# Sparse attention in a two-layer decoder trunk: probabilities left unscaled, and the attended values multiplied by inverse sums that TensorE turns into place

## The chip, the cores and the metric

The kernel runs on one core of a Trainium2 chip. The metric is the device time of one execution in microseconds (us), the median of the runs shown. TensorE is called PE below (PEld is its weight load), VectorE DVE, ScalarE ACT, GpSimd POOL; SP issues most of the DMAs.

## What is computed

Two layers of a decoder trunk over 1024 tokens of width 1024. Each layer mixes two head groups, then attends to 256 memory tokens, then runs a gated MLP with a short causal convolution. The change touches head group A only, the sparse attention. Cut to that, the reference is:

```python
_, sel = lax.top_k(score, n_sel)                    # 256 keys for each query
logits = einsum('bqhd,bqkd->bqhk', qa_b, k_sel) * A_HEAD_DIM ** -0.5
logits = where(valid[:, :, None, :], logits, -inf)
p = jax.nn.softmax(logits, axis=-1)
return einsum('bqhk,bqkd->bqhd', p, v_sel)          # 8 heads of 64, one shared key/value head
...
h = h + mixed @ w_out[l]                            # mixed: group A beside group B
```

## The kernel before, in words

Everything is float32. One TensorE matmul product of two such numbers is made of three, with operands split into a high and a low part (`xs_hi` and `xs_lo`, `w_hi` and `w_lo`; the loop is `project`, line 2371).

The sparse attention of a layer (the A stage) does not gather keys. The scores of the indexer have been turned into a mask (`score`, large where a key is refused), and attention runs over all keys up to the diagonal. The work is cut into 8 blocks of 128 queries, taken from the last (`qb` = 7, 1024 keys) to the first (`qb` = 0, 128 keys), and each block into two groups `g` of 4 heads. A block with a group is a unit; units are numbered `v` = 0 to 15 in this text, so unit 8 is block 3, group 0, with 512 keys. Each unit goes through these steps:

- **SA** (4 of them, one for each head): PE multiplies queries and keys into a PSUM bank pair (lines 2447 and 2448). DVE adds the mask and finds the row's extreme in one instruction, into `p_a` (line 2025); ACT takes the exponential in place and sums each row into `sma` (line 1361).
- Scaling: DVE inverts each sum, one column for each head, into `rca` (`normalise`, line 1998). POOL multiplies heads 0, 1 and 2 of the unit by it (`normalise_probabilities`, line 1066), DVE head 3 (`scale_probabilities`, line 2004).
- **TA**: PE turns `p_a` in pieces of 128 by 128 (line 2564), after the semaphores `pa_pool` and `pa_dve` have said that the unit is scaled. ACT, and for the last pieces of a unit with `qb` of 3 or more DVE, copy the turned pieces to `pt_a` (`evacuate_ta`, line 700).
- **VA** (once for a block, both groups): PE multiplies by the values `va` (line 2571); the result has features of two heads on its 128 partitions and the queries of four such pairs along its 512 columns. ACT copies it into `mixed` (line 1377).

The order of the A stage is written by hand in `a_events`, and PE, DVE and ACT each walk through that list. For unit `v` it holds: the projections of the memory tokens that are placed there (`KV` jobs, 8 matmuls each, line 2406, copied by DVE at line 1951), SA 0 to 2 of unit `v`, then in odd units from 3 on the VA of the block that was finished two units back, the first TA of unit `v-1`, SA 3 of unit `v`, and the other TAs of unit `v-1`. The selection of keys for the next block (`selection`, lines 1931 to 1943) is DVE work put between the SAs.

PSUM has four buffers (`ps`, each [128, 1024]). Jobs take them in turn (`claim`), so a job waits until the job four places ahead of it has been read (`drained`).

At the end of the stage ACT writes `xs_hi` of the group B rows (k = 5, 6, 7, line 1380) while block 1 is being finished, and of the other rows after VA of block 0 has been read (line 1383). DVE then writes `xs_lo` (line 2057), and the output projection reads both in the order 5, 6, 7, 4, 0, 1, 2, 3.

```python
if prev:                                  # DVE, after each SA
    normalise(*prev)
    if prev[1] >= N_POOL:
        scale_probabilities(*prev)
prev = (v, i)
...
wait_drained(act, ("VA", 0))              # ACT, end of the stage
for k in OUT_ORDER[3:]:
    A(xs_hi[:, k, :], mixed[:, k, :], ACT.Copy).then_inc(xhi_done, 1)
```

Of the kernel before, what the change touches and what calls it, by code (L numbers as in the profile page):

```python
# [253 lines left out]
N_POOL = 3  # L254
# [8 lines left out]
def program(nc, x, mem, pos, cols, gfin, w_in, w_out, w_q, w_kv, w_o, w_gu, w_dn, ident_in, vecs_in, cmask_in, h_spill, qk_spill, v_spill, cs_spill, act_spill, xm_spill, kv_spill, rows_sum, cols_sum, out):  # L263
# [3 lines left out]
    with ctx:  # L267
# [152 lines left out]
        mxa, nba, sma, rca = (cst(n, [P, 2, 4]) for n in ("mxa", "nba", "sma", "rca"))  # L420
        qs, nqs = cst("qs", [P, NB]), cst("nqs", [P, NB])
# [13 lines left out]
        def sem(name):  # L435
# [12 lines left out]
         rstd_ready, exa_done, pa_pool, pa_dve, root_done, lam_step, ms_done, memn_done, out_read, nbm_ready, pm_ready,  # L448
# [4 lines left out]
             "exb_done", "xm_done", "kvhi_done", "kvlo_done", "qmhi_done", "pthi_done", "rcolm_ready", "sum_pool", "xm_out", "ab_ready", "rca_ready", "rstd_ready", "exa_done", "pa_pool", "pa_dve", "root_done", "lam_step", "ms_done",  # L453
# [29 lines left out]
            pa_pool: 2 * N_POOL * NB, pa_dve: 2 * (4 - N_POOL) * NB, rca_ready: 8 * NB, root_done: 1, out_read: KC - 1, nbm_ready: 8, pm_ready: 8,  # L483
# [25 lines left out]
        def bank(job):  # L509
            return ps[J[name(job)] % SETS]  # L510
# [493 lines left out]
        def _(pool):  # L1004
# [55 lines left out]
            def normalise_probabilities():  # L1060

                for v, (qb, g) in enumerate(a_units()):
                    n = (qb + 1) * P
                    for i in range(N_POOL):
                        after(pool, rca_ready, 4 * v + i + 1)
                        nc.gpsimd.tensor_scalar(p_a[:, g, i, 0:n], p_a[:, g, i, 0:n], rca[:, v % 2, i:i + 1], None, ALU.mult).then_inc(pa_pool, 1)  # L1066

            split_lo(0)
            for l in range(DEPTH):
                now["layer"] = l  # L1070
                for n in range(1, U + 1):
                    if n == DOWN:
                        first_sum(0)
                        first_sum(1)
                        gate_up(0)
                        for f in range(1, NF - 1):
                            scale_up(f)
                            gate_up(f)
                        scale_up(NF - 1)
                        gate_up(NF - 1)  # L1080
                        down_differences()
                    split_lo(l * U + n)
                    if n == N_PROJ:
# [3 lines left out]
                        normalise_probabilities()  # L1087
                    if OM <= n < OM + KC:
                        sum_weights(n - OM)
# [3 lines left out]
        def _(act):  # L1093
# [149 lines left out]
            for l in range(DEPTH):  # L1243
# [111 lines left out]
                for ev in a_events():  # L1355
# [240 lines left out]
        def _(dve):  # L1596
# [137 lines left out]
            for l in range(DEPTH):  # L1734
# [257 lines left out]
                def normalise(v, i):  # L1992
                    qb, g = units[v]
                    n = (qb + 1) * P
                    after(dve, exa_done, 4 * v + i + 1)
                    if v >= 2 and i < N_POOL:
                        after(dve, pa_pool, N_POOL * (v - 2) + i + 1)
                    V.reciprocal(rca[:, v % 2, i:i + 1], sma[:, v % 2, i:i + 1]).then_inc(rca_ready, 1)  # L1998

                def scale_probabilities(v, i):  # L2000
                    qb, g = units[v]
                    n = (qb + 1) * P
                    after(dve, rca_ready, 4 * v + i + 1)
                    V.tensor_scalar(p_a[:, g, i, 0:n], p_a[:, g, i, 0:n], rca[:, v % 2, i:i + 1], None, ALU.mult).then_inc(pa_dve, 1)
# [8 lines left out]
                prev = None  # L2013
                for ev in a_events():
                    v = units.index((ev[1], ev[2])) if ev[0] in ("SA", "TA") else None
                    if ev[0] == "SA":
# [25 lines left out]
                    elif ev[0] == "KV":  # L2042
                        if prev:
                            normalise(*prev)
                            if prev[1] >= N_POOL:
                                scale_probabilities(*prev)
                            prev = None
                        keep_memory(ev[1])
                    if ev == ("SA",) + units[-1] + (3,):
                        normalise(*prev)  # L2050
                        scale_probabilities(*prev)
                        prev = None
# [289 lines left out]
        def _(pe):  # L2342
# [114 lines left out]
            for l in range(DEPTH):  # L2457
# [80 lines left out]
                for ev in a_events():  # L2538
# [18 lines left out]
                    elif ev[0] == "TA":  # L2557
                        _, qb, g, k0 = ev
                        after(pe, pa_pool, N_POOL * units.index((qb, g)) + N_POOL)
                        after(pe, pa_dve, (4 - N_POOL) * (units.index((qb, g)) + 1))  # L2560
# [4 lines left out]
                    elif ev[0] == "VA":  # L2565
                        qb = ev[1]
                        for k in range(qb + 1):
                            for g in range(2):
                                if k % 2 == 0:
                                    wait_drained(pe, ("TA", qb, g, k))  # L2570
                                ins = M(dst[DH * g:DH * g + DH, 0:HALF], va[:, k, :], pt_a[:, 1 - g, k, :], start=(k == 0), stop=(k == qb))  # L2571
# [164 lines left out]
```

## Time and profile before

| what | value |
|---|---|
| median of 3 runs | 3101.27 us (3100.66 to 3103.73) |
| the profiled execution, its own time | 3104.94 us |
| its span in the trace | 3103.1 us |
| PE busy | 2973.9 us, 96% of the span |
| DVE busy | 2199.9 us, 71% |
| ACT busy | 1489.6 us, 48% |
| POOL busy | 707.9 us, 23% |
| A stage of the first layer, by the span's clock | 431 to 587 us |
| A stage of the second layer | 1955 to 2109 us |

The profile's page gives busy time, not usefulness: an engine can be busy with work that nobody is waiting for, and idle time of an engine that is not the bound costs nothing. In the rows of a timeline the first number is the start in us from the span's start, the second how long the instruction (or the merged run of xN instructions) took; in brackets stands how long the engine had been idle and what ended that.

### The profile page before, as it was taken

The numbers are of one execution on the slowest core, as the hardware profiler recorded it, in microseconds if no ns is written. First come the engines' busy times: TensorE is split into PE (matmuls) and PEld (weight loads), VectorE is DVE, ScalarE is ACT, GpSimd is POOL, SyncE is SP. The second block draws the span as 40 slices with busy tenths as digits, with TensorE's granted clock in tenths as the row PEclk, the third lists the DMA queues.
The fourth block names the chain that finished last, engine by engine and source line by source line (L and its number), as shares of the span: only waits on it lengthen the run. The fifth ranks groups of instructions, "written<-read, shape, count | busy, mean of one in ns | idle before, by whom it ended". The sixth has DMA issues, their size and how long they took to land.

```text
span 3103.1 us, 40403 instructions
## 1 busy us (share of the span) xinstructions
PE 2973.9 (96%) x14940; PEld 2467.0 (79%) x14940; DVE 2199.9 (71%) x3602; ACT 1489.6 (48%) x2549; POOL 707.9 (23%) x390
## 2 busy tenths in 40 slices
PE   7998889999999999999999989899999999999998
PEld 6788886788887888888777978768888788888877
DVE  6677887442559989888547788763443899999783
ACT  5368866432444333344324788663332533334442
POOL 1122026322131222211221310462213222222021
PEclk9999999999999999999999999999999999999999
DMA  6553750433242222264354477204325222224542
GB/s 223 165 153 118 150 124 18 136 115 95 63 109 71 88 87 82 82 217 143 106 139 120 130 176 146 64 26 144 127 60 120 71 82 82 82 82 145 171 133 75
DMA packets 314050, 350.32 MB, mean 113 GB/s; under 512 B 21872, under 2 KB 244592, under 8 KB 313344
## 3 DMA queue, kind: packets, MB, share of 16 engines
q1 hardware_dynamic: 298912, 314.20, 34.8%
q0 software_dynamic: 6656, 16.78, 2.9%
q10 hardware_dynamic: 8288, 16.78, 1.6%
q8 instruction: 120, 1.97, 0.3%
q14 instruction: 74, 0.61, 0.1%
HBM read 270.04 MB, written 111.21 MB: 123 GB/s over the span
## 4 chain that ended last, share of the span: by engine, by line
PE 74%; DVE 11%; ACT 8%; issue 3%; DMA 2%; SPq 1%; POOL 0%; DVEq 0%; ACTq 0%; POOLq 0%
PE ps L2371 29%; PE ps L2649 8%; PE ps L2647 8%; PE ps L2648 8%; ACT above L1203 4%; PE ps L2661 3%; PE ps L2662 3%; PE ps L2663 3%; PE ps L2406 2%; PE ps L2571 2%; PE ps L2513 1%; PE ps L2564 1%; PE ps L2447 1%; PE ps L2621 1%; DVE xs_lo L1624 1%
## 5 line engine op out<-in xcount | busy, mean ns | idle before, releaser
L1022 POOL TENSOR_TENSOR w_lo<-raw,w_hi 128x1024 fp32r<-128x1024 f32 (+4 forms) x124 | 268.1, 2168 | 845.0 <-ACT w_hi L1112 843.4
L2371 PE MATMUL ps<-xs_hi,w_hi 128*128 128x512 f32 (+2 forms) x1344 | 421.8, 395 | 10.7 <-DVE xs_lo L1624 6.5
L2371 PE MATMUL ps<-xs_lo,w_hi 128*128 128x512 f32 (+2 forms) x1344 | 418.2, 393 | 0.0
L2371 PE MATMUL ps<-xs_hi,w_lo 128*128 128x512 f32 (+2 forms) x1344 | 417.5, 392 | 0.0
L2371 PEld LDWEIGHTS ps<-xs_hi,w_hi 128*128 128x128 f32 (+2 forms) x1344 | 251.9, 189 | 70.6 <-issue 12.5
L2371 PEld LDWEIGHTS ps<-xs_lo,w_hi 128*128 128x128 f32 (+2 forms) x1344 | 253.8, 189 | 56.1
L2371 PEld LDWEIGHTS ps<-xs_hi,w_lo 128*128 128x128 f32 (+2 forms) x1344 | 252.7, 188 | 55.8
L1066 POOL TENSOR_SCALAR p_a<-p_a,rca 128x1024 f32<-128x1024 f32 (+7 forms) x96 | 178.5, 1869 | 411.4 <-DVE rca L1998 411.2
L2647 PE MATMUL ps<-xs_hi,w_hi 128*128 128x512 f32 x672 | 262.6, 391 | 7.7 <-DVE w_lo L2215 4.4
L2649 PE MATMUL ps<-xs_hi,w_lo 128*128 128x512 f32 x672 | 262.2, 390 | 0.0
L2648 PE MATMUL ps<-xs_lo,w_hi 128*128 128x512 f32 x672 | 262.1, 390 | 0.0
L2063 DVE TENSOR_TENSOR h_t<-h_t,ps 128x1024 f32<-128x1024 f32 x48 | 58.6, 1220 | 275.9 <-PE ps L2371 260.8
L1502 ACT ACTIVATE w_hi<-w_sum 128x512 fp32r<-128x512 f32 x210 | 132.5, 631 | 233.8 <-DVE w_sum L2169 226.4
L2215 DVE TENSOR_TENSOR w_lo<-w_sum,w_hi 128x512 fp32r<-128x512 f32 x210 | 202.6, 965 | 20.8 <-ACT w_hi L1502 3.4
L2647 PE MATMUL ps<-act_hi,w_hi 128*128 128x512 f32 x504 | 196.6, 390 | 3.3 <-issue 2.3
L2649 PE MATMUL ps<-act_hi,w_lo 128*128 128x512 f32 x504 | 196.1, 389 | 0.0
L2648 PE MATMUL ps<-act_lo,w_hi 128*128 128x512 f32 x504 | 196.1, 389 | 0.0
L2661 PE MATMUL ps<-xs_hi,w_hi 128*128 128x512 f32 x448 | 174.8, 390 | 4.2 <-DVE xs_lo L2191 4.0
L1032 POOL TENSOR_TENSOR up<-up,rstd_f 128x512 f32<-128x512 f32 x42 | 74.1, 1764 | 457.7 <-DVE up L2293 457.7
L2663 PE MATMUL ps<-xs_hi,w_lo 128*128 128x512 f32 x448 | 174.3, 389 | 0.0
L2662 PE MATMUL ps<-xs_lo,w_hi 128*128 128x512 f32 x448 | 174.3, 389 | 0.0
L1112 ACT ACTIVATE w_hi<-raw 128x1024 fp32r<-128x1024 f32 (+4 forms) x100 | 87.4, 888 | 172.3 <-PE ps L2371 142.0
(367 smaller groups left out, 6877.3 us busy)
## 6 DMA issues: line engine op xcount, KB each, us to landing
raw<-in_w_gu SPq DMA_DIRECT2D x48, 512.0 KB, 4.5
act_spill<-cv SPq DMA_DIRECT2D x44, 512.0 KB, 6.0
raw<-in_w_in SPq DMA_DIRECT2D x32, 512.0 KB, 5.5
qk_spill<-t_hi SPq DMA_DIRECT2D x24, 512.0 KB, 3.5
qk_spill<-t_lo SPq DMA_DIRECT2D x24, 512.0 KB, 3.7
k_b<-qk_spill SPq DMA_DIRECT2D x32, 384.0 KB
gate_e<-in_w_gu SPq DMA_DIRECT2D x20, 512.0 KB, 4.0
up_e<-in_w_gu SPq DMA_DIRECT2D x20, 512.0 KB, 5.4
```

Of the source, the lines that this page charges most:

```text
L1022: nc.gpsimd.tensor_tensor(w_lo[s][:, w], raw[s][:, w], w_hi[s][:, w].bitcast(f32), ALU.subtract).then_inc(lo_done, 1)
L1066: nc.gpsimd.tensor_scalar(p_a[:, g, i, 0:n], p_a[:, g, i, 0:n], rca[:, v % 2, i:i + 1], None, ALU.mult).then_inc(pa_pool, 1)
L1203: A(signs[:, a:a + w], keys(nv + b), ACT.Sign, scale=-1.0, bias=probe[:, nv + b:nv + b + 1], accum_out=below[:, nv + b:nv + b + 1]).then_i ...
L1502: A(product_weights(q)[0], weight_source(q), ACT.Copy).then_inc(phi_done, 1)
L2215: V.tensor_tensor(lo, weight_source(q), hi.bitcast(f32), ALU.subtract).then_inc(plo_done, 1)
L2371: ins = M(dst[0:c, a:b], w[s][:, k * c:(k + 1) * c], xt[:, a:b], start=(at == 0 and w is w_hi and part == 0), stop=(at == kc - 1 and w is ...
L2647: M(dst, hi[:, wk], x_hi, start=(k == 0 and (i < 2 or to == "c")), stop=False, skip_group_check=True)
L2648: M(dst, hi[:, wk], x_lo, start=False, stop=False, skip_group_check=True)
L2649: ins = M(dst, lo[:, wk], x_hi, start=False, stop=(k == KC // 2 - 1), skip_group_check=True)
L2661: M(dst, hi[:, wk], x_hi, start=(j == 0 and p in DN_FIRST), stop=False, skip_group_check=True)
L2662: M(dst, hi[:, wk], x_lo, start=False, stop=False, skip_group_check=True)
L2663: ins = M(dst, lo[:, wk], x_hi, start=False, stop=(j == DN - 1), skip_group_check=True)
```

## The change

The probabilities are no longer scaled. `normalise`, `scale_probabilities` and POOL's `normalise_probabilities` go, and a TA waits for the exponentials alone. In their place:

- `invert_sums(v-1)` is one DVE reciprocal behind SA 1 of unit `v` (behind the very last SA for unit 15). It reads the unit's four sums, each repeated 64 times, and writes 4 times 64 columns of `rc_wide`: group 0 fills columns 0 to 63 of each of the four squares, group 1 columns 64 to 127.
- Behind the matmuls of a VA, PE turns the four squares [128 queries, 128] of `rc_wide` into columns 512 to 1023 of the same PSUM buffer. There each partition holds the inverse sum of its own head, and each column its query.
- ACT copies the values into `mixed` as before, but posts `va_copied` in place of `drained`. DVE's new `scale_values` then multiplies that part of `mixed` by the turned inverses from PSUM, and posts `drained`.

```diff
+        rc_wide = at("rc_wide", [P, 2, 4, P], f32, AB + (xb_at + 2 * T) * 4)
...
-            def normalise_probabilities():
-
-                for v, (qb, g) in enumerate(a_units()):
-                    n = (qb + 1) * P
-                    for i in range(N_POOL):
-                        after(pool, rca_ready, 4 * v + i + 1)
-                        nc.gpsimd.tensor_scalar(p_a[:, g, i, 0:n], p_a[:, g, i, 0:n], rca[:, v % 2, i:i + 1], None, ALU.mult).then_inc(pa_pool, 1)
...
-                        A(mixed[:, 0:4, qb * P:(qb + 1) * P], bank(ev)[:, 0:HALF].rearrange("p (t q) -> p t q", q=P), ACT.Copy).then_inc(drained_of(ev), 1)
+                        A(mixed[:, 0:4, qb * P:(qb + 1) * P], bank(ev)[:, 0:HALF].rearrange("p (t q) -> p t q", q=P), ACT.Copy).then_inc(va_copied, 1)
...
-                def normalise(v, i):
+                def invert_sums(v):
+
                     qb, g = units[v]
...
-                    V.reciprocal(rca[:, v % 2, i:i + 1], sma[:, v % 2, i:i + 1]).then_inc(rca_ready, 1)
-
-                def scale_probabilities(v, i):
-                    qb, g = units[v]
-                    n = (qb + 1) * P
-                    after(dve, rca_ready, 4 * v + i + 1)
-                    V.tensor_scalar(p_a[:, g, i, 0:n], p_a[:, g, i, 0:n], rca[:, v % 2, i:i + 1], None, ALU.mult).then_inc(pa_dve, 1)
+                    after(dve, exa_done, 4 * v + 4)
+                    if qb < NB - 2:
+                        wait_full(dve, ("VA", qb + 2))
+                    V.reciprocal(rc_wide[:, qb % 2, :, DH * g:DH * g + DH], sma[:, v % 2, :].unsqueeze(2).to_broadcast([P, 4, DH])).then_inc(rca_ready, 1)
+
+                def scale_values(qb):
+
+                    job = ("VA", qb)
+                    after(dve, va_copied, NB - qb)
+                    part = mixed[:, 0:4, qb * P:(qb + 1) * P]
+                    V.tensor_tensor(part, part, bank(job)[:, HALF:T].rearrange("p (t q) -> p t q", q=P), ALU.mult).then_inc(drained_of(job), 1)
...
-                        if prev:
-                            normalise(*prev)
-                            if prev[1] >= N_POOL:
-                                scale_probabilities(*prev)
-                        prev = (v, i)
+                        if v and i == 1:
+                            invert_sums(v - 1)
...
+                    elif ev[0] == "VA":
+                        scale_values(ev[1])
...
-                        after(pe, pa_pool, N_POOL * units.index((qb, g)) + N_POOL)
-                        after(pe, pa_dve, (4 - N_POOL) * (units.index((qb, g)) + 1))
+                        after(pe, exa_done, 4 * units.index((qb, g)) + 4)
...
+                        after(pe, rca_ready, 2 * (NB - qb))
+                        for i in range(4):
+                            ins = nc.tensor.transpose(dst[:, HALF + i * P:HALF + (i + 1) * P], rc_wide[:, qb % 2, i, :], ident)
```

How the order of DVE's instructions moves is best seen at two places. The first is unit 8 of the first layer (block 3, group 0, 512 keys). ISA rows with `p_a` are the SA instruction, the ISA row with `nba` alone its second half. Before:

```order
L2025 ISA p_a,nba<-ps,score,nqs 128x512 [waits full0,dve_step,full1]
L2025 ISA nba 128x1
L2025 ISA p_a,nba<-ps,score,nqs 128x512 [waits full1]
L2025 ISA nba 128x1
L1998 RECIPROCAL rca<-sma 128x1 [waits pa_pool,exa_done]
L2025 ISA p_a,nba<-ps,score,nqs 128x512 [waits full2]
L2025 ISA nba 128x1
L1998 RECIPROCAL rca<-sma 128x1 [waits pa_pool,exa_done]
```

The same place in the changed program:

```order
L2016 ISA p_a,nba<-ps,score,nqs 128x512 [waits full0,dve_step,full1]
L2016 ISA nba 128x1
L2016 ISA p_a,nba<-ps,score,nqs 128x512 [waits full1]
L2016 ISA nba 128x1
L1989 RECIPROCAL rc_wide<-sma 128x4x64 [waits full2,exa_done]
L2016 ISA p_a,nba<-ps,score,nqs 128x512 [waits full2]
L2016 ISA nba 128x1
L2016 ISA p_a,nba<-ps,score,nqs 128x512 [waits full0]
```

A reciprocal of 256 columns now stands between SA 1 and SA 2, where one of a single column stood, and the one behind SA 2 is gone.

The second place is the end of the stage on DVE, from the last SA to the first residual sum of the output projection. Before:

```order
L1998 RECIPROCAL rca<-sma 128x1 [waits exa_done]
L2004 TENSOR_SCALAR p_a<-p_a,rca 128x128 [waits rca_ready]
L1951 COPY kv_st<-ps 128x128 [waits kv_out0,full2]
L1951 COPY kv_st<-ps 128x128 [waits kv_out0,full3]
L1951 COPY kv_st<-ps 128x128 [waits kv_out1,full0]
L1951 COPY kv_st<-ps 128x128 [waits kv_out1,full1]
L2057 TENSOR_TENSOR xs_lo<-mixed,xs_hi 128x1024 [waits xhi_done,full2]
L2057 TENSOR_TENSOR xs_lo<-mixed,xs_hi 128x1024 [waits xhi_done] x7
```

And in the changed program:

```order
L1989 RECIPROCAL rc_wide<-sma 128x4x64 [waits full0,exa_done]
L1942 COPY kv_st<-ps 128x128 [waits kv_out0,full2]
L1942 COPY kv_st<-ps 128x128 [waits kv_out0,full3]
L1942 COPY kv_st<-ps 128x128 [waits kv_out1,full0]
L1942 COPY kv_st<-ps 128x128 [waits kv_out1,full1]
L1996 TENSOR_TENSOR mixed<-mixed,ps 128x4x128 [waits va_copied]
L2040 TENSOR_TENSOR xs_lo<-mixed,xs_hi 128x1024 [waits xhi_done,full2]
L2040 TENSOR_TENSOR xs_lo<-mixed,xs_hi 128x1024 [waits xhi_done] x7
```

The multiplication of block 0 stands ahead of all eight `xs_lo`, also of the three that hold group B rows.

## Rows read from the trace of the kernel before

**Rows 1.** The page: busy time, share of the span, instructions.

```profile
PE 2973.9 (96%) x14940; PEld 2467.0 (79%) x14940; DVE 2199.9 (71%) x3602; ACT 1489.6 (48%) x2549; POOL 707.9 (23%) x390
```

**Rows 2.** Busy time in stretches: length, each engine's busy time (instructions), granted clock, DMA share, GB/s.

```profile
431.00:587.00 156.00, 142.01 (x919) 106.80 (x919) 109.92 (x281) 95.67 (x185) 89.27 (x48) 0.98 0.11 32
1955.00:2109.40 154.40, 140.38 (x913) 105.62 (x911) 109.15 (x281) 95.00 (x182) 89.23 (x48) 0.98 0.11 30
...
447.00:470.00 23.00, 19.48 (x132) 17.99 (x131) 15.46 (x29) 11.45 (x17) 11.54 (x4) 0.85 0.27 75
```

**Rows 3.** Waits from 430 to 600 us: us in total, times, longest.

```profile
POOL p_a L1066 <- DVE rca L1998: 205.5, 24, 151.1
PE ps L2447 <- ACT pt_a L700: 5.0, 8, 1.0
PE ps L2564 <- DVE p_a L2004: 1.4, 2, 0.7
```

**Rows 4.** Instructions that read `rca`, whole span: ns shortest/median/longest, first and last start.

```profile
L1998 DVE RECIPROCAL rca<-sma x128: 150/159/165, 434.5 to 2103.6; 128x1 f32<-128x1 f32 x128
L1066 POOL TENSOR_SCALAR p_a<-p_a,rca x96: 602/1866/4386, 434.7 to 2100.5; 128x1024 f32<-128x1024 f32 x12, 128x896 f32<-128x896 f32 x12, 128x768 f32<-128x768 f32 x12, 128x640 f32<-128x640 f32 x12
```

**Rows 5.** Wider reciprocals (by line), DVE on 256 columns (timeline), on 512 (groups).

```profile
L2097 DVE RECIPROCAL rca<-sma x8: 166/169/172, 727.4 to 2320.7; 128x4 f32<-128x4 f32 x8
...
L2009 DVE RECIPROCAL rsb<-ssb x2: 339/340/340, 446.7 to 1969.6; 128x32 f32<-128x32 f32 x2
...
565.67 0.35 DVE L2004 TENSOR_SCALAR p_a<-p_a,rca 128x256 f32<-128x256 f32 x1
...
L2290 DVE TENSOR_TENSOR gs<-ps,kept 128x512 f32<-128x512 f32 x42 | 29.1, 692 | 23.0 <-PE ps L2649 23.0
```

**Rows 6.** Timeline of unit 8: SA on DVE, exponential and copy on ACT, transposes and next SA on PE.

```profile
530.72 0.75 DVE L2025 CUSTOM_DVE_ANT_0 p_a<-ps,score,nqs 128x512 f32<-128x512 f32 x1
...
531.39 0.08 DVE L2025 DVE_READ_ACCUMULATOR2_ANT nba<- 128x1 f32 x1
...
531.76 0.73 DVE L2025 CUSTOM_DVE_ANT_0 p_a<-ps,score,nqs 128x512 f32<-128x512 f32 x1
...
531.96 1.48 PE L2564 MATMUL ps<-ident_r,p_a 128*128 128x128 f32 x12
...
532.54 0.72 ACT L1361 ACTIVATE p_a<-p_a,nba 128x512 f32<-128x512 f32 x1 [0.18 <-DVE nba L2025]
...
533.26 1.00 ACT L700 ACTIVATE pt_a<-ps 128x1024 f32<-128x1024 f32 x1
...
534.32 0.50 PE L2447 MATMUL ps<-k_a,q_a 128*128 128x512 f32 x1 [0.88 <-ACT pt_a L700]
```

**Rows 7.** Timeline: unit 4 (768 keys), last SA 1 matmul, SA 2; VA in unit 5.

```profile
490.36 0.28 PE L2448 MATMUL ps<-k_a,q_a 128*128 128x256 f32 x1
...
490.54 0.69 DVE L2004 TENSOR_SCALAR p_a<-p_a,rca 128x896 f32<-128x896 f32 x1
...
492.15 1.00 DVE L2025 CUSTOM_DVE_ANT_0 p_a<-ps,score,nqs 128x768 f32<-128x768 f32 x1
...
498.82 6.23 PE L2571 MATMUL ps<-pt_a,va 128*64 128x512 f32 x28
```

**Rows 8.** Timeline at the start: scaling of head 3 of unit 0, and late transposes.

```profile
442.35 1.59 DVE L2004 TENSOR_SCALAR p_a<-p_a,rca 128x1024 f32<-128x1024 f32 x1
...
452.51 1.97 PE L2564 MATMUL ps<-ident_r,p_a 128*128 128x128 f32 x8 [1.84 <-DVE nba L2025]
```

**Rows 9.** Timeline of the stage's end: VA of block 0, `xs_lo`, output projection.

```profile
584.88 1.83 PE L2571 MATMUL ps<-pt_a,va 128*64 128x512 f32 x4
...
584.99 3.50 DVE L2057 TENSOR_TENSOR xs_lo<-mixed,xs_hi 128x1024 fp32r<-128x1024 f32 x3
...
586.64 0.73 PE L2371 MATMUL ps<-xs_hi,w_hi 128*128 128x512 f32 x2
586.75 0.60 ACT L1377 ACTIVATE mixed<-ps 128x512 f32<-128x512 f32 x1 [1.16 <-PE ps L2571]
```

More of the change, by code:

```diff
@@ L253 @@
 SETS = 4
-N_POOL = 3
 FIRST_SEL = (B_HEADS - 1) * NB + 4
@@ L447, in program @@
          dve_step, src_done, idx_done, exb_done, xm_done, kvhi_done, kvlo_done, qmhi_done, pthi_done, rcolm_ready, sum_pool, xm_out, ab_ready, rca_ready,
-         rstd_ready, exa_done, pa_pool, pa_dve, root_done, lam_step, ms_done, memn_done, out_read, nbm_ready, pm_ready,
+         rstd_ready, exa_done, va_copied, root_done, lam_step, ms_done, memn_done, out_read, nbm_ready, pm_ready,
          gate_c, conv_done, silu_done, ahi_done, alo_done, rsm_done, sum_done, phi_done, plo_done, product_done, first_kept, second_read, c12_read, c21_read, gate_done, ga_done, xraw_done, xsum_done, up_read, qhi_done, qlo_done, vb_read, v_out, idx_dma, idx_rest, qa_dma, probe_done, count_done, low_done, thr_done, halves_go,
@@ L452, in program @@
              "mem_dma", "dve_step", "src_done", "idx_done",
-             "exb_done", "xm_done", "kvhi_done", "kvlo_done", "qmhi_done", "pthi_done", "rcolm_ready", "sum_pool", "xm_out", "ab_ready", "rca_ready", "rstd_ready", "exa_done", "pa_pool", "pa_dve", "root_done", "lam_step", "ms_done",
+             "exb_done", "xm_done", "kvhi_done", "kvlo_done", "qmhi_done", "pthi_done", "rcolm_ready", "sum_pool", "xm_out", "ab_ready", "rca_ready", "rstd_ready", "exa_done", "va_copied", "root_done", "lam_step", "ms_done",
              "memn_done", "out_read", "nbm_ready", "pm_ready", "gate_c", "conv_done", "silu_done",
@@ L482, in program @@
             idx_done: len(SEL) * I_HEADS, exb_done: 2 * B_HEADS * NB, ab_ready: B_HEADS * NB, exa_done: 8 * NB,
-            pa_pool: 2 * N_POOL * NB, pa_dve: 2 * (4 - N_POOL) * NB, rca_ready: 8 * NB, root_done: 1, out_read: KC - 1, nbm_ready: 8, pm_ready: 8,
+            rca_ready: 2 * NB, va_copied: NB, root_done: 1, out_read: KC - 1, nbm_ready: 8, pm_ready: 8,
             gate_c: NF, conv_done: 2 * NF, silu_done: NF, scaled: NF - 1, ahi_done: FG[0], alo_done: FG[0], rsm_done: B_HEADS,
@@ L1991, in _ @@
                 units = a_units()
-                def normalise(v, i):
+                def invert_sums(v):
                     qb, g = units[v]
-                    n = (qb + 1) * P
-                    after(dve, exa_done, 4 * v + i + 1)
-                    if v >= 2 and i < N_POOL:
-                        after(dve, pa_pool, N_POOL * (v - 2) + i + 1)
-                    V.reciprocal(rca[:, v % 2, i:i + 1], sma[:, v % 2, i:i + 1]).then_inc(rca_ready, 1)
-                def scale_probabilities(v, i):
-                    qb, g = units[v]
-                    n = (qb + 1) * P
-                    after(dve, rca_ready, 4 * v + i + 1)
-                    V.tensor_scalar(p_a[:, g, i, 0:n], p_a[:, g, i, 0:n], rca[:, v % 2, i:i + 1], None, ALU.mult).then_inc(pa_dve, 1)
+                    after(dve, exa_done, 4 * v + 4)
[7 more added lines that the diff above has]
+                    V.tensor_tensor(part, part, bank(job)[:, HALF:T].rearrange("p (t q) -> p t q", q=P), ALU.mult).then_inc(drained_of(job), 1)
                 def scale_head(h):
@@ L2011, in scale_head @@
                                     ALU.mult).then_inc(rsm_done, 1)
-                prev = None
                 for ev in a_events():
@@ L2042, in _ @@
                     elif ev[0] == "KV":
[L2043 to L2047, printed above, removed]
                         keep_memory(ev[1])
+                    elif ev[0] == "VA":
+                        scale_values(ev[1])
                     if ev == ("SA",) + units[-1] + (3,):
-                        normalise(*prev)
-                        scale_probabilities(*prev)
-                        prev = None
+                        invert_sums(len(units) - 1)
                 wait_full(dve, a_transposes(*units[-1])[-1])
@@ L2570, in _ @@
                                     wait_drained(pe, ("TA", qb, g, k))
-                                ins = M(dst[DH * g:DH * g + DH, 0:HALF], va[:, k, :], pt_a[:, 1 - g, k, :], start=(k == 0), stop=(k == qb))
+                                M(dst[DH * g:DH * g + DH, 0:HALF], va[:, k, :], pt_a[:, 1 - g, k, :], start=(k == 0), stop=(k == qb))
+                        after(pe, rca_ready, 2 * (NB - qb))
+                        for i in range(4):
+                            ins = nc.tensor.transpose(dst[:, HALF + i * P:HALF + (i + 1) * P], rc_wide[:, qb % 2, i, :], ident)
                     ins.then_inc(full_of(ev), 1)
```

1 line of the change is left out of this document (removed).

## The prediction

> **What bounds the kernel now.** I read the page first: PE is busy for 96% of the span [rows 1], so the question for any edit is whether it adds to PE's work or to one of its waits. The stretches of the two A stages come next. In each, PE is busy for 142.0 of 156.0 us and for 140.4 of 154.4 us, so it idles 14 us in each, 28 us in all [rows 2]. DVE and ACT are busy for 110 and 96 us of the first, POOL for 89. Nothing in this stage is far from being the bound, and the waits tell which one is. POOL's big entry is POOL waiting for DVE, and most of that is time ahead of the stage [rows 3]. PE waits for ACT's copies of turned probabilities; for the scaling itself, which this change removes, it waits 1.4 us in the whole first stage [rows 3]. So the 178 us of POOL work that go (96 at a median of 1.87 us) are beside the path [rows 4].
>
> Where the waits fall shows in the timeline of unit 8 [rows 6]. An even unit has no VA. PE runs through its SAs and transposes and then needs the PSUM buffer of the first transposes. ACT reads that buffer only behind the exponential of SA 2, which needs SA 2 on DVE. The chain is: DVE SA 2 starts at 531.76, its exponential at 532.54, ACT's copy at 533.26, and PE's next SA at 534.32, after 0.88 us of idling. Whatever delays SA 2 of an even unit on DVE delays PE one for one. In an odd unit from 3 on, PE has VA matmuls to do, 6.2 us of them for block 6 [rows 7], and DVE has room.
>
> **The change, part by part, for one layer.**
>
> *Removed, worth nothing or little.* 64 reciprocals of one column, 16 scalings on DVE, 48 on POOL. What each gives back shows where the new instruction goes in, below.
>
> *The wide reciprocal.* 16 for a layer, 128x256 from 4 sums. No row has that width. One column takes 0.160 us [rows 4], 4 columns 0.169, 32 columns 0.340 [rows 5]. From 4 to 32 that is (0.340 - 0.169)/28 = 0.0061 us a column, far from one column a cycle as other operations run: 256 columns of a scaling take 0.35 us [rows 5]. Continued, 0.340 + 224 x 0.0061 = 1.71 us. Bounds: 0.35 us if the width turns out to cost what the scaling costs, and 8 x 0.340 = 2.7 us if the 32-column row is scaled up whole. I take 1.7, since it continues the only rows of this very operation. The next DVE instruction starts some 0.08 us before the end of one, as SA 1 and its second half show (530.72 to 531.39, for 0.75 us [rows 6]); so 1.65 us on DVE.
>
> The Trainium skill, "VectorE: DVE Perf Modes", section "First, the fixed hardware budget", says that Reciprocal runs as an iterated divide with a repeat count of 8. Read as eight cycles a column at its 0.96 GHz, that is an estimate of 2.1 us, 2.3 with the fixed part, and the sum below would grow by some 8 us. The two widths in the trace agree with "iterated", at about six cycles.
>
> *Where it stands in even units.* It goes between SA 1 and SA 2. Unit 8: SA 1 leaves DVE at 531.39, plus 1.65 makes 533.04, against 531.76 before [rows 6]: **+1.3 us**, and PE's idling grows from 0.88 to about 2.2 us. Units 10 and 12 have the same rows with shorter tiles, and unit 2 has no scaling ahead of its SA 2 either, since a KV job had taken it: also 1.3. In unit 4 DVE also did a scaling of 0.69 us between SA 0 and SA 1; without it SA 1 can start when its matmuls end (490.36 + 0.28 = 490.64, where the scaling held DVE until 491.1), so SA 2 starts at 490.64 + 0.94 + 1.65 = 493.2 against 492.15 [rows 7]: **+1.0**, and I take the same for units 6 and 14. Sum over even units: 4 x 1.3 + 3 x 1.0 = **8.2 us**.
>
> *In odd units* the reciprocal lies beside VA matmuls. Unit 1 has no VA and is bound by DVE; there the 1.59 us scaling of head 3 of unit 0 goes [rows 8], and a 1.65 us reciprocal comes, with four short ones gone: -0.1 to -0.3, taken as nothing. If VA were no longer cover, each odd unit would cost like an even one; the only thin place is unit 15, whose VA (block 1) has 8 matmuls against the 28 shown. There the copies that ACT has queued come about 1 us later, and the KV job that reuses the buffer of the last transposes waits for part of it: **+0.4**.
>
> *Four transposes a block on PE.* 12 take 1.48 us [rows 6], so 4 take 0.49; they stand behind VA, where PE is the bound: 7 blocks, **3.4 us**. Their wait for `rca_ready` is met a whole unit earlier. The multiplication by the turned inverses on DVE (0.69 us, as the row of 512 columns from PSUM [rows 5]) starts behind ACT's 0.60 us copy and ends before the matmuls of SA 3 do, since PE puts 8 transposes and that SA behind it. It costs nothing as long as those two cover it.
>
> *The end of the stage.* Before, DVE had the three `xs_lo` of group B rows under way at 584.99, 1.17 us each, and the output projection started at 586.64, as VA ended [rows 9]. Now `scale_values(0)` is ahead of them in DVE's queue and waits for VA of block 0, its transposes and ACT's copy. So from 586.64: transposes 0.49, start of the copy 0.11, copy 0.60, multiplication 0.69, first `xs_lo` 1.17, and 0.1 for semaphores: the projection starts 3.2 us later. The next `xs_lo` take 1.17 us each against six matmuls of 0.23 us, so PE does not wait again. ACT's `xs_hi` of the late rows come 1.3 us later but ahead of their `xs_lo`. **+3.2 us**, the transposes of block 0 among them. The weights of the next tile come from queues that move along with PE.
>
> *Sum.* 8.2 + 0.4 + 3.4 + 3.2 = 15.2 us a layer, 30.4 for two. The second layer's stage has the same length and busy times within 2 us [rows 2]. Behind the stage PE is busy without a gap, so nothing swallows the delay. The profiled execution took 3104.9 us, 3.7 above the median of 3101.3; the same 30.4 on the median gives 3131.7.
>
> **Rivals.**
>
> *Cheap reciprocal.* If 256 columns take 0.35 us, the even units cost nothing (SA 2 of unit 8 would start at 531.7 as before), units 4, 6 and 14 win some 0.3 each, unit 1 wins 1.6. Left are 3.4 + 3.2 - 0.9 - 1.6 = 4.1 us a layer: 3109.5. For it: broadcast input, a plain stream. Against: the 32-column row is twice the one-column row [rows 4, 5], which a column a cycle would not give. Chance 0.10.
>
> *Lower clock.* In 447 to 470 the granted clock is 0.85 [rows 2], between its two levels, 1.2 and 2.4 GHz, and behind a wait of 1.84 us eight transposes take 1.97 us [rows 8], 0.246 each against 0.123 in unit 8: the lower level. The new waits of 2.2 us in even units are longer than that one. If three of them in a layer bring the clock down for as long as in that stretch (15% of 23 us, 3.5 us lost each), that is 21 us more: 3152. Against: PE in those units works for 3 us and more on either side. The Trainium skill, "TensorE: Matmul & The Clock Gate", Part 1, has the clock fall after idle time and return with sustained work, which would act in the same way. Chance 0.08.
>
> *Part of it hidden.* The selection work of DVE, or the copies, have slack that I have counted as path, or the output projection's start overlaps more than I allow; a third of the sum goes: 3120. Chance 0.14.
>
> *Faster.* One mechanism: DVE and POOL scaling keep the chain of each unit late, and with both gone PE's idling in the stages vanishes. That is -28.0, with 16 x 0.49 = 7.9 of transposes and 2 x 2.7 at the ends: -14.7, so 3087. It decides if the wide reciprocal is at or under the 0.35 us that it would need to fit the gap of SA 1 to SA 2, and if ACT, not DVE, turns out never to be late. For it: DVE has 70% of these stretches and loses the scalings. Against: PE waited for the scaling only 1.4 us in a stage, and the other waits end on ACT copies that stay [rows 3]. Chance 0.04.
>
> **How the numbers follow.** The forecast, with the reciprocal between 1.3 and 2.7 us, has a chance of 0.64 and spans 3131.7 - 14 x 0.4 = 3126 to 3131.7 + 14 x 1.0 = 3146 (14 even units). Adding the case that is hidden in part below, and part of the clock case above, gives 3113 to 3148. Some 0.2% (6 us) can be told from no change here. Slower by more: the forecast, lower clock, partly hidden (0.86) and most of the cheap case (0.06), 0.92. Within: 0.04. Faster: 0.04.
>
> **What would show it.** The line of the wide reciprocal at about 1.7 us; in unit 8 PE's wait for the copy at 2.2 us where 0.88 stood; the same in the other even units; four transposes of about 0.12 us behind each VA; a wait of 2.7 us on the first `xs_lo` at the output projection; POOL 178 us less busy, with no effect. PE's busy time should rise by about 8 us and its idle time by about 22. I am wrong if the reciprocal is under 0.6 us, if SA 2 of even units starts when it did, or if the projection starts right behind the transposes.

## The result: 1.3% slower, and the profile after

| | median | runs |
|---|---|---|
| before | 3102.5 us | 3100.66 to 3105.7, 4 runs |
| changed | 3143.1 us | 3139.46 to 3144.87, 4 runs |
| ratio | 1.0129 | 95% interval 1.0117 to 1.0141 |

The change costs 40.6 us, against 30.4 forecast. The profiled execution has a span of 3139.7 us, 36.6 above the one before. The page of the changed kernel, busy time by engine (answers to [rows 1]):

```profile
PE 2993.2 (95%) x15004; PEld 2477.6 (79%) x15004; DVE 2231.4 (71%) x3490; ACT 1489.5 (47%) x2549; POOL 529.1 (17%) x294
```

POOL has lost its 179 us, and the kernel is no faster for it. DVE has 112 instructions fewer and is busy for 31.5 us more. PE is busy for 19 us more, though 64 transposes make only 8: the rest must be matmuls that took longer. Its idle time rose by 17 us (146.5 against 129.2).

The new instructions, by the tile `rc_wide` (ns shortest/median/longest):

```profile
L2556 PE MATMUL ps<-ident_r,rc_wide x64: 272/273/329, 483.8 to 2139.3; 128*128 128x128 f32 x64
L1989 DVE RECIPROCAL rc_wide<-sma x32: 1744/1748/1753, 446.3 to 2133.3; 128x256 f32<-128x256 f32 x32
```

1.748 us for 256 columns, where the continuation of the 4 and 32 columns [rows 5] had given 1.71. Now unit 8 in the timeline, the place of [rows 6]:

```profile
533.28 0.74 DVE L2016 CUSTOM_DVE_ANT_0 p_a<-ps,score,nqs 128x512 f32<-128x512 f32 x1
...
533.95 1.75 DVE L1989 RECIPROCAL rc_wide<-sma 128x256 f32<-128x256 f32 x1
...
535.61 0.65 DVE L2016 CUSTOM_DVE_ANT_0 p_a<-ps,score,nqs 128x512 f32<-128x512 f32 x1
...
536.31 0.72 ACT L1352 ACTIVATE p_a<-p_a,nba 128x512 f32<-128x512 f32 x1 [1.39 <-DVE nba L2016]
536.33 0.66 PE L2546 MATMUL ps<-ident_r,p_a 128*128 128x128 f32 x4 [0.76 <-DVE nba L2016]
...
537.03 1.00 ACT L700 ACTIVATE pt_a<-ps 128x1024 f32<-128x1024 f32 x1
...
538.08 0.51 PE L2430 MATMUL ps<-k_a,q_a 128*128 128x512 f32 x1 [1.10 <-ACT pt_a L700]
538.42 0.60 PE L2431 MATMUL ps<-k_a,q_a 128*128 128x512 f32 x1
538.82 0.63 PE L2430 MATMUL ps<-k_a,q_a 128*128 128x512 f32 x1
539.25 0.63 PE L2431 MATMUL ps<-k_a,q_a 128*128 128x512 f32 x1
539.70 0.79 PE L2430 MATMUL ps<-k_a,q_a 128*128 128x512 f32 x1
```

The reader is to see three things. SA 2 starts 2.33 us behind SA 1 (533.28 to 535.61), where it was 1.04 (530.72 to 531.76): 1.3 us, the forecast. PE waits 0.76 us for SA 2 to be read and 1.10 us for ACT's copy, 1.86 us where it was 0.88. (Before, a second wait of 0.42 us followed at 535.93, which the changed kernel does not have.) And the SA matmuls behind that wait start 0.43 us apart instead of 0.23. That is the lower of the clock's two levels, and in the blocks that follow the granted clock is below 1.00, too:

```profile
519.65:540.90 21.25, 19.39 (x120) 13.38 (x120) 15.98 (x33) 11.39 (x23) 0.00 (x0) 0.94 0.12 32
540.90:558.70 17.80, 16.09 (x107) 11.63 (x108) 13.08 (x27) 8.02 (x18) 0.00 (x0) 0.97 0.13 37
558.70:575.60 16.90, 14.61 (x92) 10.11 (x92) 8.39 (x22) 8.09 (x22) 0.00 (x0) 0.90 0.14 40
575.60:587.00 11.40, 9.55 (x50) 5.54 (x50) 6.57 (x22) 6.30 (x20) 0.00 (x0) 0.85 0.00 0
```

Those are the stretches from VA of block 5 to VA of block 1 of the changed kernel (granted clock third from the right). In the kernel before, the same four stretches, and all of the stage from 470 us on, have 1.00:

```profile
517.50:536.70 19.20, 17.90 (x117) 12.59 (x118) 14.59 (x40) 11.63 (x23) 11.78 (x7) 1.00 0.13 35
536.70:552.30 15.60, 14.79 (x102) 10.93 (x102) 10.81 (x33) 7.69 (x19) 8.38 (x7) 1.00 0.15 43
552.30:566.00 13.70, 12.42 (x91) 9.32 (x90) 7.20 (x31) 8.48 (x22) 7.04 (x7) 1.00 0.17 50
566.00:574.70 8.70, 7.00 (x46) 4.58 (x48) 4.14 (x26) 6.48 (x20) 4.55 (x6) 1.00 0.00 1
```

Finer stretches show that the lower level comes in three bouts, one behind the waits of each of units 8, 10 and 12:

```profile
538.00:542.00 4.00, 3.92 (x10) 1.92 (x12) 3.44 (x7) 2.98 (x7) 0.00 (x0) 0.57 0.02 4
558.00:562.00 4.00, 4.00 (x14) 1.48 (x15) 2.96 (x7) 2.38 (x8) 0.00 (x0) 0.62 0.00 0
576.00:580.00 4.00, 4.00 (x12) 0.96 (x8) 1.67 (x3) 1.17 (x5) 0.00 (x0) 0.57 0.00 0
```

In each of these units PE waits twice, with a few matmuls between: 0.76 and 1.10 us, 0.68 and 1.03, 1.05 and 1.04. The second layer has the same waits and three bouts at the same places. The two waits of unit 6 (0.61 and 0.77 us) and of unit 14 (0.41 and 1.00) had no bout behind them. In the chain of waits, VA of block 3 takes 5.28 us where it took 3.58, VA of block 2 takes 4.49 where it took 2.79 or 2.80: 16 and 12 matmuls of which the first run at half speed.

The end of the stage (answers to [rows 9]):

```profile
600.78 0.69 DVE L1996 TENSOR_TENSOR mixed<-mixed,ps 128x512 f32<-128x512 f32 x1 [3.12 <-ACT mixed L1368]
601.39 3.49 DVE L2040 TENSOR_TENSOR xs_lo<-mixed,xs_hi 128x1024 fp32r<-128x1024 f32 x3
...
602.75 0.72 PE L2354 MATMUL ps<-xs_hi,w_hi 128*128 128x512 f32 x2 [2.64 <-DVE xs_lo L2040]
603.29 1.04 PE L2354 MATMUL ps<-xs_lo,w_hi 128*128 128x512 f32 x2
604.13 1.05 PE L2354 MATMUL ps<-xs_hi,w_lo 128*128 128x512 f32 x2
```

DVE waits for ACT's copy, then multiplies, then makes the first `xs_lo`; PE waits 2.64 us. Behind that wait, too, matmuls are at the lower level: the first two start 0.27 us apart, the eight behind them 0.42 to 0.43 us, and the first 5 us of the projection had a granted clock of 0.66.

Where the stage grew, in us from PE's first SA (read off the timeline, first layer; the second is within 0.3 us in both kernels). The start of VA is given for each block:

| | 7 | 6 | 5 | 4 | 3 | 2 | 1 | 0 | projection |
|---|---|---|---|---|---|---|---|---|---|
| before | 47.1 | 68.5 | 87.2 | 106.3 | 122.0 | 135.7 | 144.3 | 154.6 | 156.3 |
| changed | 48.0 | 70.9 | 90.8 | 112.0 | 129.8 | 146.8 | 158.1 | 168.9 | 173.9 |
| growth of the step | 0.9 | 1.5 | 1.2 | 2.1 | 2.1 | 3.3 | 2.7 | 0.5 | 3.3 |
| forecast | 1.3 | 1.5 | 1.5 | 1.8 | 1.8 | 1.8 | 1.5 | 0.9 | 3.2 |

The stage takes 17.6 us more in each layer, 35 for both, and the slow start of the projection behind it some 1.5 us more each (its first 16 matmuls took 5.32 us, against 3.78 before): 38 of the 40.6. The time outside the two stages (the span less the stages) is not the same in every profiled execution: it was 2790.7 us before and 2792.0 changed, 2789.1 to 2793.6 in seven of the nine kernels below, 2783.8 in the one with extra transposes and 2796.2 in the last one. So the stage lengths are used below beside the medians, and a few us between two medians that no stage shows are not explained.

### The profile page after: what moved, and what is told of

Read it like the earlier page. It is cut to its first block, busy times and chain, and to the rows that moved or that the text cites. A ratio compares the mean times of both kernels' runs of the same rounds, so it can differ in the third digit from the quotient of the medians.

```text
span 3139.7 us, 40263 instructions
## 1 busy us (share of the span) xinstructions
PE 2993.2 (95%) x15004; PEld 2477.6 (79%) x15004; DVE 2231.4 (71%) x3490; ACT 1489.5 (47%) x2549; POOL 529.1 (17%) x294
## 4 chain that ended last, share of the span: by engine, by line
PE 75%; DVE 11%; ACT 8%; issue 3%; DMA 2%; POOL 0%; SPq 0%; DVEq 0%; ACTq 0%; POOLq 0%
PE ps L2354 28%; PE ps L2632 8%; PE ps L2633 8%; PE ps L2634 8%; ACT above L1194 3%; PE ps L2389 3%; PE ps L2646 3%; PE ps L2648 3%; PE ps L2647 3%; PE ps L2553 2%; PE ps L2496 2%; PE ps L2430 1%; PE ps L2606 1%; PE ps L2431 1%; DVE p_a L2016 1%
## 5 line engine op out<-in xcount | busy, mean ns | idle before, releaser
L2633 PE MATMUL ps<-act_lo,w_hi 128*128 128x512 f32 x504 | 196.1, 389 | 0.0
L2632 PEld LDWEIGHTS ps<-xs_hi,w_hi 128*128 128x128 f32 x672 | 126.6, 188 | 36.9 <-issue 5.8
L1352 ACT ACTIVATE p_a<-p_a,nba 128x896 f32<-128x896 f32 (+7 forms) x128 | 98.9, 773 | 116.6 <-DVE nba L2016 116.4
```

The lines of the kernel that those rows point to most:

```text
L1352: A(p_a[:, g, i, 0:n], p_a[:, g, i, 0:n], ACT.Exp, scale=-1.0, bias=nba[:, v % 2, i:i + 1], accum_out=sma[:, v % 2, i:i + 1]).then_inc(exa ...
L2632: M(dst, hi[:, wk], x_hi, start=(k == 0 and (i < 2 or to == "c")), stop=False, skip_group_check=True)
L2633: M(dst, hi[:, wk], x_lo, start=False, stop=False, skip_group_check=True)
```

## The experiments

Kernels measured together share the runs of the kernel before, whose median was 3102.2 in the first and second set and 3103.1 in the third.

**The same reciprocals, in odd units only.** The reciprocal of unit v-2 goes ahead of SA 0 and that of unit v-1 behind SA 1 of each odd unit.

```diff
+                        if v >= 3 and v % 2 and i == 0:
+                            invert_sums(v - 2)
                         wait_full(dve, ev)
...
-                        if v and i == 1:
+                        if v % 2 and i == 1:
                             invert_sums(v - 1)
```

> The same 32 wide reciprocals of 1.75 us, all of them in odd units (unit v-2 ahead of SA 0, unit v-1 behind SA 1), none in even ones. Theory A, the place is what costs (SA 2 of an even unit is on the chain): the even units' stalls go, and with them the lower clock behind them, so 16 to 22 us less than the changed kernel, 3121 to 3127 us. Theory B, the reciprocals cost as DVE work wherever they stand: at most 3 us less, 3140 us.

Measured: 3118.2 us (3117.5 to 3120.0), ratio to before 1.0051 (1.0035 to 1.0068): 25 us less than the changed kernel, more than the 16 to 22 expected. The stage takes 161.9 and 161.3 us instead of 173.9 and 173.8. The clock, in the same place:

```profile
477.00:520.00 43.00, 41.61 (x255) 27.65 (x252) 39.33 (x64) 26.72 (x46) 0.00 (x0) 1.00 0.00 1
520.00:555.00 35.00, 32.97 (x225) 24.59 (x223) 27.27 (x58) 19.32 (x43) 0.00 (x0) 1.00 0.13 38
```

DVE does the same 32 reciprocals of the same width, and is busy for 91% of the first of these stretches, against 86% of the same stretch in the changed kernel. Theory B falls. What costs most is SA 2 of the even units being late, not DVE's load.

**A short reciprocal, widened on POOL.**

```diff
-                    if qb < NB - 2:
-                        wait_full(dve, ("VA", qb + 2))
-                    V.reciprocal(rc_wide[:, qb % 2, :, DH * g:DH * g + DH], sma[:, v % 2, :].unsqueeze(2).to_broadcast([P, 4, DH])).then_inc(rca_ready, 1)
+                    if v >= 2:
+                        after(dve, wide_done, v - 1)
+                    V.reciprocal(rca[:, v % 2, :], sma[:, v % 2, :]).then_inc(rca_ready, 1)
...
+                    after(pool, rca_ready, v + 1)
+                    if qb < NB - 2:
+                        wait_full(pool, ("VA", qb + 2))
+                    nc.gpsimd.tensor_copy(rc_wide[:, qb % 2, :, DH * g:DH * g + DH], rca[:, v % 2, :].unsqueeze(2).to_broadcast([P, 4, DH])).then_inc(wide_done, 1)
```

> DVE inverts 4 columns (about 0.17 us), and POOL, idle here, writes the 256 columns. Theory A, the 1.75 us of DVE in even units and the lower clock that follows are what costs beyond the transposes and the end: 20 to 26 us less than the changed kernel, 3117 to 3123 us, with a granted clock of 1.0 from block 4 on. Theory B, transposes, the multiplication of the values and the end are most of it: about 5 us less, 3138 us.

Measured: 3110.1 us (3106.9 to 3112.2), ratio to before 1.0024 (1.0015 to 1.0033): 33 us less than the changed kernel, more than expected. The stage takes 157.3 us in both layers, so the width of the reciprocal on DVE, with what it did to the clock, was worth 16.6 us a layer. From 475 us to the end of the stage the granted clock is 1.00, as theory A had it. POOL's part is one row:

```profile
L1067 POOL COPY rc_wide<-rca x32: 400/402/1103, 447.8 to 2101.0; 128x256 f32<-128x256 f32 x32
```

PE starts VA of block 7 at 44.2 us, against 48.0 changed and 47.1 before: the removal of the scalings does give something, 2.9 us in the crowded start, once nothing takes its place. And from VA of block 7 to VA of block 0 the stage takes 108.0 us against 107.5 before, though the transposes of seven blocks, 3.4 us by the forecast's price, were added: some 2.9 us more came back there. In the kernel before, PE's waits from 430 to 600 us had two that [rows 3] does not show and that end on DVE:

```profile
PE ps L2564 <- DVE nba L2025: 3.3, 2, 1.8
PE ps L2447 <- DVE kv_st L1951: 1.4, 1, 1.4
```

With the short reciprocal the one for `kv_st`, in the crowded start, is gone, and so is the 1.4 us for the scaling [rows 3]; the waits of the SA matmuls for ACT's copies are 3.9 us instead of 5.0. That is 3.9 of the 5.8 us; the rest was not taken apart.

**Two `xs_lo` ahead of the last multiplication.**

```diff
-                    elif ev[0] == "VA":
+                    elif ev[0] == "VA" and ev[1]:
                         scale_values(ev[1])
...
                 for n, k in enumerate(OUT_ORDER):
+                    if n == 2:
+                        scale_values(0)
```

> The first two xs_lo of group B rows stand ahead of the multiplication of block 0 on DVE. Theory: the output projection starts right behind the transposes, 2.6 us earlier in each layer, 5.2 us less than the changed kernel, 3138 us. Rival, the same wait comes back at the third row (k = 7 or 4): 0 to 1 us less.

Measured: 3134.4 us (3127.1 to 3137.6), ratio to before 1.0099 (1.0080 to 1.0117): 8.7 us less, where 5.2 were expected. The stage is 171.1 us in both layers, 2.8 and 2.7 less, which makes 5.5 of them. The rest lies behind it. The first 5 us of the output projection, in the changed kernel and then in this one:

```profile
602.70:607.70 5.00, 4.95 (x15) 3.96 (x16) 5.00 (x5) 4.69 (x6) 0.68 (x1) 0.66 0.85 252
```

```profile
597.60:602.60 5.00, 5.00 (x24) 4.01 (x23) 4.38 (x6) 4.04 (x5) 0.00 (x0) 1.00 0.91 275
```

PE is busy for all of the 5 us in both, with 15 matmuls in the one and 24 in the other (two of them transposes that are just ending), at clocks of 0.66 and 1.00. By the timeline the first 16 matmuls of the projection take 5.32 us in the changed kernel and 3.81 here, 1.5 us less in each layer. So a wait of 2.6 us at this place cost some 4.2.

It does not always. PE waits 2.63 or 2.64 us for the first `xs_lo` in both layers of six kernels of this text (the changed one, the two ahead of this, and the next three). Behind ten of the twelve waits the first 16 matmuls took 5.1 to 5.3 us, behind two of them 3.7 to 3.8 us with no loss: in the second layer of the kernel with the reciprocals in odd units, and in the first layer of the kernel with extra transposes:

```profile
595.78 0.70 PE L2355 MATMUL ps<-xs_hi,w_hi 128*128 128x512 f32 x2 [2.64 <-DVE xs_lo L2041]
596.33 0.62 PE L2355 MATMUL ps<-xs_lo,w_hi 128*128 128x512 f32 x2
596.79 0.62 PE L2355 MATMUL ps<-xs_hi,w_lo 128*128 128x512 f32 x2
```

**One transpose in place of four.** The values of all head pairs are multiplied by the inverse sums of the first pair.

```diff
-                    V.tensor_tensor(part, part, bank(job)[:, HALF:T].rearrange("p (t q) -> p t q", q=P), ALU.mult).then_inc(drained_of(job), 1)
+                    V.tensor_tensor(part, part, bank(job)[:, HALF:HALF + P].unsqueeze(1).to_broadcast([P, 4, P]), ALU.mult).then_inc(drained_of(job), 1)
...
-                        for i in range(4):
-                            ins = nc.tensor.transpose(dst[:, HALF + i * P:HALF + (i + 1) * P], rc_wide[:, qb % 2, i, :], ident)
+                        ins = nc.tensor.transpose(dst[:, HALF:HALF + P], rc_wide[:, qb % 2, 0, :], ident)
```

> One transpose of inverse sums behind each VA in place of four; the values of all four head pairs are multiplied by the inverse sums of the first pair. Theory: PE is the bound there, so 16 x 3 transposes of 0.12 us, 5.9 us less than the changed kernel, 3137 us. Rival, they lie beside waits that come anyway: 0 to 1 us less.

Measured: 3134.3 us (3132.8 to 3135.4), ratio to before 1.0101 (1.0086 to 1.0116), 8.8 us less than the changed kernel, where 5.9 were expected. The stages are 170.3 and 170.7 us, 3.6 and 3.1 less, which is 24 transposes of 0.13 to 0.15 us; the other 2 us are within what the rest of the program differs by. PE is the bound behind VA.

**Extra transposes, to keep PE at work.**

```diff
+FILL = 3
...
                                 ins = nc.tensor.transpose(dst[:, a:a + P], p_a[:, g, i, k * P:(k + 1) * P], ident)
+                        if g == 1 and 1 <= qb <= 4 and ev == a_transposes(qb, g)[-1]:
+                            for _ in range(FILL):
+                                for i in range(4):
+                                    a = (k - k0) * HALF + i * P
+                                    ins = nc.tensor.transpose(dst[:, a:a + P], p_a[:, g, i, k * P:(k + 1) * P], ident)
```

> The changed kernel, but PE turns the last pieces of units 7, 9, 11 and 13 four times over (12 extra transposes, 1.5 us at the full clock), in even units where it then waits. Theory C, the lower clock in blocks 3 to 1 comes from these waits and costs 4 to 5 us a layer on its own: the clock stays at 1.0 there and the time falls by 5 to 10 us in spite of the extra work, to 3133 to 3138 us. Rival, the clock has nothing to do with the waits, or its loss is hidden in them: the same time, or up to 10 us more since the copies of those pieces come later.

Measured: 3131.4 us (3125.4 to 3132.5), ratio to before 1.0097 (1.0081 to 1.0112): 11.7 us less than the changed kernel, with 96 transposes more. 5 to 10 us were expected. The stages are 170.1 and 169.7 us, 3.8 and 4.1 less. Part of the rest is the first layer's projection, which in this execution started without the lower clock; the profiled execution is also the fastest of the four, by 6 us. The four stretches of the first layer:

```profile
519.00:541.00 22.00, 20.82 (x138) 14.68 (x136) 16.95 (x34) 11.08 (x23) 0.00 (x0) 1.00 0.11 31
541.00:559.00 18.00, 17.30 (x123) 13.12 (x120) 12.43 (x27) 8.79 (x21) 0.00 (x0) 1.00 0.13 38
559.00:576.00 17.00, 15.46 (x118) 12.64 (x115) 9.68 (x28) 10.07 (x26) 0.00 (x0) 1.00 0.13 39
576.00:590.00 14.00, 13.37 (x110) 11.81 (x110) 8.07 (x19) 8.22 (x22) 0.00 (x0) 1.00 0.01 4
```

The clock stays up in both layers, from block 5 to the end of the stage. In unit 8 the extra transposes stand where PE had waited, and the wait of 1.10 us is gone (0.41 us is left a little later). The lower level in blocks 4 to 1 came from PE's waits and cost at least some 4 us a layer by itself, since the extra work can only have added to the time. Theory C holds.

**Each reciprocal twice.**

```diff
+                    link(V.reciprocal(rc_wide[:, qb % 2, :, DH * g:DH * g + DH], sma[:, v % 2, :].unsqueeze(2).to_broadcast([P, 4, DH])))
                     V.reciprocal(rc_wide[:, qb % 2, :, DH * g:DH * g + DH], sma[:, v % 2, :].unsqueeze(2).to_broadcast([P, 4, DH])).then_inc(rca_ready, 1)
```

> Each wide reciprocal is made twice. Theory A, it is on the path in units 1, 2, 4, ... 14: at least 8 x 1.8 us a layer, 29 us in all, and 35 to 45 with more time at the lower clock: 3172 to 3188 us. Theory B, DVE has slack where it stands: under 10 us more.

Measured: 3187.8 us (3187.0 to 3189.1), 44.8 us more than the changed kernel: the upper end of theory A. The stages are 196.1 and 195.5 us, 22 more each, for 28 us of added reciprocals in each. 8 x 1.8 us are 14 of the 22. The granted clock is below 1.00 in every quarter of the first stage, where the changed kernel had 1.00 from 480 to 519 us:

```profile
430.00:480.00 50.00, 38.41 (x250) 34.45 (x249) 38.15 (x56) 27.93 (x44) 0.00 (x0) 0.90 0.17 45
480.00:530.00 50.00, 42.73 (x240) 29.07 (x240) 45.52 (x68) 27.08 (x47) 0.00 (x0) 0.91 0.00 1
530.00:570.00 40.00, 35.26 (x216) 24.66 (x212) 31.11 (x52) 16.17 (x33) 0.00 (x0) 0.90 0.12 33
570.00:620.00 50.00, 40.84 (x235) 28.07 (x236) 34.23 (x67) 23.17 (x59) 0.00 (x0) 0.83 0.06 17
```

How the 22 us divide between clock and odd units whose cover ran out was not taken apart.

**Short reciprocal and early `xs_lo` together.** The edits are those of the two kernels above.

> r_short and end_first together. In the stage r_short took 157.3 us from the first SA to the output projection, the kernel before 156.3; the projection would start 2.8 us earlier and without the lower clock behind the wait (about 2 us), twice. So 9 us less than r_short's 3110: 3101 us, level with the kernel before or up to 3 us faster. Rival, with DVE relieved the wait at the end was hidden by something else: 3107 us or more.

Measured: 3101.7 us (3100.6 to 3104.6, 11 runs), ratio to before 1.0002 (0.9993 to 1.0011): level. The stages are 154.4 and 155.7 us against 156.3 and 156.1.

**DVE copies the first turned pieces in even units too.**

```diff
-            return job[1] >= 3 and job == a_transposes(job[1], job[2])[-1]
+            turned = a_transposes(job[1], job[2])
+            return job[1] >= 3 and job == turned[-1] or job[2] == 1 and job[1] >= 1 and job == turned[0]
```

> short_end, and DVE instead of ACT copies the first turned pieces in even units (blocks 7 to 1), right behind SA 2, where ACT does it behind the exponential of SA 2. PE's wait in even units, about 1 us, ends on that copy: some 0.5 us a unit less, 5 to 8 us in all, 3094 to 3098 us. Rival, SA 3 on DVE comes 1.2 us later for it, and its exponential and the next copies with it: no gain, or 5 us more.

Measured: 3103.4 us (3101.1 to 3109.5, 11 runs), ratio 1.0006 (0.9997 to 1.0015), stages 155.1 and 155.0 us. No gain; the rival is right. PE's waits for ACT's copies of turned pieces in the first stage shrink from 4.4 to 3.6 us, and new ones for DVE's copies, 1.6 us, take their place.

**Group B multiplications on the idle POOL.** On top of the level version:

```diff
-                        link(V.reciprocal(rsb[:, :], ssb[:, :]))
-                    V.tensor_tensor(out_b[:, h, :, :], out_b[:, h, :, :], rsb[:, h * NB:(h + 1) * NB].unsqueeze(2).to_broadcast([P, NB, P]),
-                                    ALU.mult).then_inc(rsm_done, 1)
+                        V.reciprocal(rsb[:, :], ssb[:, :]).then_inc(rsb_ready, 1)
...
+                after(pool, rsb_ready, 1)
+                for h in range(B_HEADS):
+                    nc.gpsimd.tensor_tensor(out_b[:, h, :, :], out_b[:, h, :, :], rsb[:, h * NB:(h + 1) * NB].unsqueeze(2).to_broadcast([P, NB, P]),
+                                            ALU.mult).then_inc(rsm_done, 1)
```

> short_end, and the four multiplications of group B heads in unit 1 (128x1024, 1.22 us each on DVE, three of them on the chain of waits there) go to POOL, which the change has left idle in this stage. Some 3.7 us a layer leave the chain; POOL takes about 2.4 us for each and is done before PE turns the heads. 5 to 8 us less than short_end's 3101.7: 3094 to 3097 us, faster than both kernels by a little. Rival, PE's start then waits for ACT's exponentials and copies instead: at most 2 us less.

Measured: 3100.5 us (3096.8 to 3105.0, 11 runs), ratio to before 0.9990 (0.9981 to 0.9999): 3 us faster than the kernel before, just clear of no change and less than expected. Against the level version the step is 1.2 us by the medians, within the noise of the two sets of runs. The stages are 153.7 and 153.3 us, some 5 us less than before for both. VA of block 7 starts at 43.2 and 43.1 us, only 1.0 us earlier than in the best layer of the version below it: PE's waits for DVE's SA in the first stage fall from 3.6 to 1.7 us, while its wait for an ACT copy of turned pieces there grows from 0.3 to 1.1 us, as the rival had it. So the multiplications of 1.22 us were not the only thing on that chain.

## Why the prediction was right, and where its sum was short

- **Slower, by a late SA 2 in even units.** Right, and shown: with the same instructions moved to odd units, 25 of 40.6 us are gone; with the short reciprocal, 33.
- **The price of the wide reciprocal.** 1.71 forecast, 1.748 measured. Taking the slope of the two nearest widths of the same operation was the right choice between bounds of 0.35 and 2.7. The eight cycles a column that could be read from the repeat count in the Trainium skill, "VectorE: DVE Perf Modes", section "First, the fixed hardware budget", give an estimate of 2.1 us and more; (1.748 - 0.340)/224 is 0.0063 us, six cycles at the page's 0.96 GHz, so the measurement decides.
- **What the wide reciprocal cost in its places, and what cancelled it.** The sum had 8.6 us a layer for it (8.2 and 0.4); with the short one the stage is 16.6 us shorter. For the removed scalings the sum had nothing; with the short reciprocal they gave back 2.9 us at the start and some 2.9 between VA of block 7 and of block 0. The two errors have opposite signs, so the sum is nearer to the measured time than its largest term deserves. That part is luck.
- **Unit 1 and unit 2.** 1.3 forecast, 0.9 measured.
- **Units 4 to 8.** 1.5, 1.5 and 1.8 forecast, 1.5, 1.2 and 2.1 measured. The wait of unit 8 came in two pieces, 0.76 and 1.10 us, not as one of 2.2.
- **Blocks 3 to 1: the term that was mis-sized.** The sum had 1.8, 1.8 and 1.5 us, and 2.1, 3.3 and 2.7 were measured. The step that was short is "Where it stands in even units": it priced each stall as its length alone and left the clock to a rival with a chance of 0.08. The waits of units 8, 10 and 12, 1.7 to 2.1 us in two pieces, did bring the lower level, and the VA matmuls behind two of them, 16 and 12 with the first ones at half speed, took 1.7 us more each. That rival was right in kind and in the number, three drops in each layer, but not in the size: it had 3.5 us for each, and the kernel with extra transposes shows at least some 4 us for the three.
- **Transposes.** 3.4 us and 0.5 forecast for 32; the kernel with a quarter of them was 3.1 to 3.6 us a layer faster, which 24 x 0.123 = 3.0 puts just below.
- **The end of the stage.** A wait of 2.7 us forecast, 2.64 measured, and the step of the stage 3.3 against 3.2. But "PE does not wait again" was taken to mean that nothing else is lost. Eight of the first ten matmuls ran at the lower level, 1.5 us more for each layer; moving two `xs_lo` ahead gave 8.7 us back instead of 5.2.
- **Unit 15.** 0.9 with its transposes forecast, 0.5 measured.
- **Cover of odd units.** It held at one reciprocal, and in the kernel with all reciprocals there, too, with 2.0 to 2.6 us of loss at the start and 1 us in unit 15, against the kernel with the short reciprocal.
- **Faster, by 28 us of idling that would vanish.** Wrong: with every scaling gone and a short reciprocal the stage is still 157.3 us, 1.0 us above the one before. Less than 6 us a layer came back, of 14 us of idling. The argument against it was not quite right either: beside the scaling and ACT's copies, PE waited 4.7 us for DVE (3.3 for SA, 1.4 for `kv_st`).
- **Part of it hidden.** A third of the sum less would have been 3101.3 + 20.3 = 3121.6 us, not 3120; nothing hangs on it.
- **Busy and idle.** 8 busy and 22 idle were forecast, 19 and 17 came: the slow matmuls count as busy.

## What to carry to other kernels

Before an instruction is made wider to save another engine's work, find the instruction queued behind it and ask whether TensorE waits for that one: here 16 instructions of 1.75 us on a far from full engine cost 16.6 us a layer, and moving seven of them to the places beside took 12 of these away. A wait of some 2 us on TensorE, in one piece or in two close together, is to be priced once as it stands and once with matmuls at half speed behind it: where the lower clock came here it cost 1.3 to 1.5 us on top, and it did not come every time. And work taken off an engine that nobody waits for gives back little: POOL's 179 us, with DVE's scalings, made the kernel faster in none of the runs until POOL took over DVE's group B multiplications, and then by 3 us.

## What the runs showed that I had not expected

Behind a wait of 2.64 us eight of the next ten matmuls took 0.20 us more each, and two such waits of twelve cost them nothing; the single waits of about 1 us in the kernel before, in the same stage, left the clock at 1.00, but two of 0.7 to 1.1 us close together, 1.7 us and more in all, did not. Twelve useless transposes put into or beside each of eight such gaps, 96 in all, made the kernel 11.7 us faster. POOL spread 4 columns to 256 in 0.40 us, less than a quarter of what DVE took to invert the 256; and a group B multiplication of 128x1024 took it 1.89 us, against 1.22 on DVE and 2.4 that I had taken from POOL's other work.
